# A decoder step with mixture of experts: the release of the gather buffers gets semaphores of its own

## What was changed

The one counter `t_done` no longer tells GpSimd when a buffer is free. There are two new semaphores, `hg_free[0]` and `hg_free[1]`. After the eight transposes of each turn, TensorE waits for `t_done` to reach the count that those transposes leave, and then raises `hg_free[u]` by one. GpSimd waits on `hg_free[u]`; VectorE raises each of them once before the stage, so that the counts begin at one. VectorE still waits on `t_done`.

```diff
-        idx_ld, hg_ld = ([sem(f"{w}{u}") for u in range(2)] for w in ("slot_rows_loaded", "rows_gathered"))
+        idx_ld, hg_ld, hg_free = ([sem(f"{w}{u}") for u in range(2)] for w in ("slot_rows_loaded", "rows_gathered", "rows_turned"))
...
             def gather_rows(first_slot, u, freed, loaded, tick_no):
 
-                pool.wait_ge(t_done, freed)
+                pool.wait_ge(hg_free[u], freed)
...
-                        gather_rows(i * (2 * MAXR * CAP) + j * CAP + (2 + u) * MAXR * CAP, u, j * 32 + i * 4 + (2 * u + 2),
+                        gather_rows(i * (2 * MAXR * CAP) + j * CAP + (2 + u) * MAXR * CAP, u, j * 8 + i + 2,
...
-                        gather_rows(j * CAP + (CAP + u * MAXR * CAP), u, j * 32 + (2 * (NE - 2 + u) + 2), j * 128 + 128, j * ticks + (NE - 2 + NT + u + 1))
+                        gather_rows(j * CAP + (CAP + u * MAXR * CAP), u, j * 8 + 9, j * 128 + 128, j * ticks + (NE - 2 + NT + u + 1))
...
                     for k in range(4):
                         ins = pe.transpose(ps[:, b, P * k:P * k + P], hg[:, u, (4 * b + k) * P:(4 * b + k + 1) * P], ident[:])
                     ins.then_inc(t_done, 1)
+                pe.wait_ge(t_done, j * 32 + n * 2 + 2)
+                pe.sem_inc(hg_free[u], 1)
...
             dve.sem_inc(hgt_made, 2)
             dve.sem_inc(x2_made, NT)
+            for u in range(2):
+                dve.sem_inc(hg_free[u], 1)
```

## What the kernel has to compute

```python
def chunk(hf):                     # hf: 576 normalised rows of 1024
    glog = (hf @ w_rg + b_rg)      # 4 expert groups, the best one is taken
    gsel = jnp.argmax(glog, axis=-1)
    ...
    top_v, top_i = lax.top_k(elog, TOP_K_INNER)      # 2 of the group's 4 experts
    wts = jax.nn.softmax(top_v, axis=-1) * gw
    ...
    a = jnp.einsum('cd,edf->cef', hf, w_gate)        # w_gate, w_up: 16 x 1024 x 256
    b = jnp.einsum('cd,edf->cef', hf, w_up)
    act = jax.nn.silu(a) * b * comb[..., None]
    return jnp.einsum('cef,efd->cd', act, w_down)    # w_down: 16 x 256 x 1024
```

## Baseline

| what | value |
|---|---|
| median of 3 runs | 950.12 us (949.55 to 953.05) |
| the profiled execution | 949.55 us, span in the profile 947.9 us |
| TensorE matmul (PE) busy | 872.9 us, 92% of the span |
| TensorE weight load (PEld) busy | 591.2 us, 62% |
| VectorE (DVE) busy | 353.1 us, 37% |
| ScalarE (ACT) busy | 185.3 us, 20% |
| GpSimd (POOL) busy | 161.8 us, 17% |
| chain of work that ended last | TensorE 85% of the span, DMA 4%, VectorE 4%, ScalarE 3% |
| transposes of the gathered rows (line 1396) | 128 |

### Profiler output for the unedited kernel

One profiled execution on the slowest core, in us unless ns is written; L12 is line 12 of the kernel. 1 busy time (PEld: TensorE's weight loads), 2 busy tenths in 40 slices (PEclk: granted clock), 3 DMA queues, 4 the chain that ended last, 5 costly groups with the idle time before them and its releaser, 6 DMA issues.

```text
span 947.9 us, 11906 instructions
## 1 busy us (share of the span) xinstructions
PE 872.9 (92%) x4183; PEld 591.2 (62%) x4183; DVE 353.1 (37%) x949; ACT 185.3 (20%) x464; POOL 161.8 (17%) x172
## 2 busy tenths in 40 slices
PE   2999999999998988989989999998899999995994
PEld 2455678777786875445757764564677777752441
DVE  3069702355524226665383320235111111113422
ACT  2011113211112414444410000112011111121221
POOL 2039102200011102335000000012311111104000
PEclk9999999999998986999998999998999999997998
DMA  8530574505115674000205127037599999946001
GB/s 263 136 113 1 162 257 141 58 6 177 38 44 131 168 207 123 1 1 1 101 0 154 50 90 268 23 129 261 172 350 372 357 369 362 373 146 211 34 23 55
DMA packets 116079, 140.51 MB, mean 148 GB/s; under 512 B 39170, under 2 KB 95538, under 8 KB 115914
## 3 DMA queue, kind: packets, MB, share of 16 engines
q1 hardware_dynamic: 93084, 110.17, 36.5%
q0 software_dynamic: 5072, 15.52, 4.6%
q10 hardware_dynamic: 17878, 14.21, 4.5%
HBM read 118.65 MB, written 23.33 MB: 150 GB/s over the span
## 4 chain that ended last, share of the span: by engine, by line
PE 85%; DMA 4%; DVE 4%; ACT 3%; issue 1%; POOL 1%; POOLq 0%; DVEq 0%; ACTq 0%
PE ps L994 66%; PE ps L1248 3%; PE ps L1212 2%; PE ps L1001 2%; PE ps L1234 2%; DMA g_cols<-in_norm_g 2%; PE ps L1396 1%; ACT kvct L1520 1%; POOL row_of_slot L935 1%; PE ps L1115 1%; PE ps L1109 1%; PE ps L1015 1%; DMA kernel_taps<-raw 1%; PE ps L1206 1%; DMA wgu<-expert_rows,pos_i 1%
## 5 line engine op out<-in xcount | busy, mean ns | idle before, releaser
L994 PE MATMUL ps<-hT,w_slot 128*128 128x288 f32 x640 | 155.7, 406 | 0.0
L994 PEld LDWEIGHTS ps<-hT,w_slot 128*128 128x128 f32 x640 | 121.4, 190 | 34.1 <-issue 0.6
L994 PE MATMUL ps<-w_slot,hT 128*128 128x512 f32 (+1 forms) x320 | 128.7, 562 | 0.8 <-ACT hT L1520 0.8
L994 PE MATMUL ps<-wgu,hT 128*128 128x256 f32 x512 | 115.7, 385 | 1.5 <-issue 0.8
L994 PEld LDWEIGHTS ps<-wgu,hT 128*128 128x128 f32 x512 | 97.7, 193 | 15.3 <-issue 1.2
L994 PEld LDWEIGHTS ps<-w_slot,hT 128*128 128x128 f32 x320 | 61.2, 193 | 63.7 <-issue 44.5
L2224 DVE SCALAR_TENSOR_TENSOR th<-th,ps 128x256 f32<-128x256 f32 x16 | 6.7, 421 | 149.6 <-ACT th L1716 149.6
L994 PE MATMUL ps<-merged,actT 128*128 128x512 f32 x128 | 57.7, 593 | 1.5 <-ACT actT L1720 1.5
L994 PE MATMUL ps<-w_slot,merged 128*128 128x512 f32 x128 | 55.6, 594 | 1.1 <-DVE merged L1783 1.1
L994 PEld LDWEIGHTS ps<-w_slot,merged 128*128 128x128 f32 x128 | 24.1, 190 | 30.7 <-issue 29.2
L994 PEld LDWEIGHTS ps<-merged,actT 128*128 128x128 f32 x128 | 23.1, 190 | 24.7 <-issue 24.6
(11 more groups left out here) (379 smaller groups left out, 1161.1 us busy)
## 6 DMA issues: line engine op xcount, KB each, us to landing
wgu<-in_w_exp_gate SPq DMA_DIRECT2D x16, 1024.0 KB, 7.3
wgu<-in_w_exp_up SPq DMA_DIRECT2D x16, 1024.0 KB, 11.2
merged<-in_w_exp_down SPq DMA_DIRECT2D x16, 1024.0 KB, 10.3
w_slot<-in_w_in SPq DMA_DIRECT2D x8, 1024.0 KB, 6.6
expert_rows<-onsaT ACTq DMA_DIRECT2D x16, 512.0 KB, 7.7
hT<-gates_by_features SPq DMA_DIRECT2D x8, 576.0 KB, 4.5
w_slot<-in_w_o SPq DMA_DIRECT2D x2, 2048.0 KB, 16.0
w_slot<-in_w_ple_gate SPq DMA_DIRECT2D x2, 2048.0 KB, 17.8
```

The costliest lines, as they stand in the source:

```text
L994: ins = pe.matmul(out, a, b, start=(n == 0), stop=(n == len(pairs) - 1))
```

## On the chip

Slower: a run takes 1.2% more time than it did.

The changed kernel takes 960.81 us (median of 6 runs, 957.39 to 966.40) against 949.84 us for the kernel before in the same runs (947.60 to 953.05). The ratio is 1.0121, 95% interval 1.0080 to 1.0164: it is slower by about 11 us, or 1.2%. The profiled execution took 963.33 us, with a span of 961.7 us.

A forecast was written before the change was run, and what follows sets the result against it. TensorE was taken to bound the expert stage; 0.17 + 0.06 + 0.10 = 0.33 us a turn, plus an estimated 0.1, over 14 turns gave 14 x 0.43 = 6.0 us, hence 956.0 us, range 952.0 to 961.0.

The forecast's parts named there:

- TensorE bounds the expert stage: Expert stage, 673 to 840 us: TensorE sets the pace, busy 164.93 of 167.00 us at full granted clock of 1.00.
- GpSimd and the gathers don't matter: GpSimd waits for the same event through another semaphore; gathers have slack, feeding transposes about one expert later.
- 14 of the 16 turns count: Turns of gathered rows: the first two precede waits for other engines anyway, so 14 x 0.43 = 6.0 us.
- a lost overlap of 0.17 us: After each turn: the next product's first matmul no longer starts 0.17 us ahead of the transposes' end.
- 0.06 us for the signal: After each turn: TensorE starts 0.06 us after what it waited for, as seen with VectorE's copy early in the stage.
- 0.10 us for a product that starts on a drained engine: Product after each turn: 0.10 us more, from a group of 32 taking 7.17 us after a wait, 7.07 in steady flow.
- the way to the other side: After each turn: sequencer sees transposes end without draining the pipe; 0.15 us or less lost, about 951.5 us in all.
- the new semaphore instruction and the product's three waits with their computed values add 0.1 us: Ahead of the product after each turn: work until now hidden behind the transposes, estimated at 0.1 us, isolated by no row.
- the instruction which raises the semaphore stops TensorE: Rival set up for the experiments: raising alone leaves some tenths of a us idle after each turn, 955 us or more.

## Looking back

### Why the prediction was right in its mechanism and too small in its sum

The forecast was 956.0 us, 5.9 us over the kernel before; measured were 960.81 us, 11.0 us over it. The main cause of the slowdown: after each turn of gathered rows TensorE waits for the end of its own transposes, in a stage where it had no idle time, and everything that it used to do while they ran now comes after them. The loop over the experts, from its first transposes to the last down product, took 165.44 us before and 175.97 us after, 10.53 us more over 14 turns; with the wait and the raising moved behind the next product it took 165.44 us again, and the whole kernel 947.88 us against 949.37 us for the kernel before beside it (ratio 0.9993, 0.9965 to 1.0022).

- That TensorE bounds the expert stage, and that every idle moment there goes into the time: right. From 690 to 840 us it was busy for all 150.00 us before and for 144.05 us after, at a granted clock of 1.00 in both, and of the 10.97 us between the medians the loop brought 10.53 us.
- That GpSimd and the gathers don't matter, since they have slack: right. In the changed kernel no transposes in the loop wait for a DMA, and GpSimd's load of row numbers begins at most 0.1 us later after the transposes' end than before (0.82 against 0.73 us for buffer 0, 0.74 against 0.66 for buffer 1). With the wait and the raising moved behind the product, where it begins just as late, GpSimd also waits on the new semaphore, and no time is lost.
- That 14 of the 16 turns count, because the first two are followed by waits for other engines anyway: right. The idle stretches put down to the transposes are 14, 6.9 us in all.
- That a lost overlap of 0.17 us, 0.06 us for the signal and 0.10 us for a product that starts on a drained engine make 0.33 us a turn: near in the sum, in part by luck. With the product's three waits put ahead of the new wait, the product starts 0.10 us after the transposes' end instead of 0.17 us ahead of it, and its group takes 3.67 us instead of 3.60: 0.34 us a turn, 4.78 us over the loop. The gap was 0.10 us and not 0.06, the longer product 0.07 us and not 0.10, and the gap also holds the raising, which the prediction had counted in another term. No kernel with the bare wait right ahead of the product was run.
- That TensorE might see the end of its transposes without draining, at 0.15 us or less a turn (the way to the other side): it fell. Each turn lost 0.75 us in the changed kernel, and 0.34 us with the product's waits moved ahead.
- That the new semaphore instruction and the product's three waits with their computed values add 0.1 us: wrong, and this is the step that failed. The prediction took it as an estimate, with the remark that no row isolates it. The three waits with their arithmetic alone were 0.41 us a turn (0.75 less 0.34), four times as much, and the largest term of the sum. 14 x 0.43 gave 6.0 us; 14 x 0.75 is 10.5 us.

The failed term can be followed in the trace. Besides the matmuls and weight loads it records the register and semaphore instructions that TensorE's sequencer carries out itself; the views shown above leave these out. The wait and the raising are one such instruction. In the changed kernel these begin behind the modelled end of the transposes, in us, for one turn of each half of the loop:

| what begins | buffer 1 (turn at 721.94) | buffer 0 (turn at 734.03) |
|---|---|---|
| the wait for the transposes, with the raising | 0.04 | 0.04 |
| the product's waits and their arithmetic | 0.20 (a wait), 0.31 (register) | 0.19, 0.34, 0.44 (register) |
| the product's first weight load | 0.39 | 0.58 |
| its first matmul | 0.40 | 0.59 |

So the signal is back after 0.04 us, and from there to the product pass 0.36 and 0.55 us, one instruction after the other. With the product's waits moved ahead, while the transposes ran, the weight load begins 0.07 to 0.08 us after the transposes' end and the first matmul after 0.10 us, in both halves. In the kernel before, both halves showed 0.87 us from the start of the transposes to that of the product, so the same waits were there and hidden.

The rival that the instruction which raises the semaphore stops TensorE fell: raised without a wait, it cost nothing (949.52 us, ratio 0.9994, 0.9970 to 1.0018). Behind a wait it is not free: with the wait alone the loop took 173.08 us, 0.55 us more a turn than before, and the changed kernel 0.21 us more than that. The trace shows why: without the raising the wait has no instruction of its own but rides on the first register instruction of the product, which again begins 0.04 us after the transposes' end, and the product follows after 0.13 us (buffer 1, that one instruction) or 0.44 us (buffer 0, three of them). What a wait or a raising would cost singly, with nothing else behind it, no run shows.

Why a wait in that place weighs so much: in the Trainium skill, the page "Perfetto Trace Analysis", section "Tensor Engine Instruction (MATMUL, LD_WEIGHTS)", has a matmul pushed into a hardware wait queue, where it waits for its semaphores, while the sequencer goes on to the next instruction. For an instruction of the sequencer alone, the same page of the Trainium skill, section "Sequencer-only Instruction (DRAIN, etc)", has the sequencer itself sit in the wait and read on only afterwards. The traces agree: in the changed kernel all that the table lists begins one after the other behind the wait, and with the wait and the raising moved behind the product the sequencer had handed out all of the product's matmuls before it came to the wait, as the wait was over 0.04 us after the transposes' end and GpSimd was released at 754.02 us at the latest, while the product ran until 756.63 us.

### What to carry to other kernels

TensorE, waiting here for its own work, gave up everything that its sequencer had done ahead, so the price was not only the lost overlap and the drained pipe (0.34 us, with the raising) but all the waits and their register arithmetic up to the next matmul (0.41 us); count these instructions before the sum is made. If such a signal is needed, put the wait behind the next independent block of work, where it cost nothing here and freed the buffer just as soon (0.82 us after the transposes for buffer 0, 0.74 us for buffer 1, as with the wait ahead of the product). Where the finishing instruction can raise a counter itself, as the transposes did with the old one, no wait on the engine is needed at all.

### What was not expected of the hardware

- TensorE's sequencer runs further ahead than thought. The pair placed behind a product of 3.60 us was forecast to release the buffer 3.5 us later; GpSimd started no later than in the changed kernel (0.82 us after the transposes for buffer 0 in both).
- What an instruction costs hangs on what stands ahead of it: the same raising of a semaphore cost nothing alone, and joined to a wait it made the turn 0.21 us longer than the wait without it.
- TensorE sees the end of its own transposes fast: the instruction that waits for them begins 0.04 us after their modelled end.
